# Sixteen double places for the expert weights, and the second memory projection unsplit between the router's steps

## What was changed

The expert ring gets 16 places of two blocks each: six in the activation buffer, one in the buffer h, six over the weight stream's buffers (three over the raw ring, three over the split halves), two more in the activation buffer and two in x. A load now moves two blocks. The eight mem2 tiles leave the split stream: they are loaded as four double pieces through the expert ring and multiplied unsplit, five of them in the router's steps and three behind the expert down products 1 to 3, and their value halves are transposed in the router's steps and not behind the experts. The norm of the memory is no longer split. The split stream stops at the last tile of "memo" and starts again with "gdnin": its first six tiles are loaded behind the last expert load, and its first two splits follow the expert stage.

```diff
-RING_X = 14
+RING_X = 16
+MEM2_ORDER = (2, 3, 6, 7, 0, 1, 4, 5)
...
-        RING_TILES = (24, 26, 20, 22, 4, 6, 12, 14, 16, 18, 0, 2, 8, 10)
-        slot_of = lambda s: AF[:, RING_TILES[s]:RING_TILES[s] + 2, :].rearrange("p k s -> p (k s)")
+        af_place = lambda k: AF[:, k:k + 4, :].rearrange("p k s -> p (k s)")
+        w_place = lambda k: W_PLACES[:, k:k + 2, :].rearrange("p k s -> p (k s)")
+        RING_PLACES = (af_place(24), af_place(20), H[:, 4:8, :].rearrange("p k s -> p (k s)"), af_place(4), af_place(12),
+                       af_place(16), w_place(0), w_place(2), w_place(4), w_place(6), w_place(8), w_place(10),
+                       af_place(0), af_place(8), X[:, 0:4, :].rearrange("p k s -> p (k s)"),
+                       X[:, 4:8, :].rearrange("p k s -> p (k s)"))
+        FIRST_RAW, FIRST_SPLIT = 6, 9
...
-        PIECES_OF = {"gate": range(4), "down": range(4, 6), "extra": range(6), "turn": ()}
-        queue = []
+        PIECES_OF = {"gate": range(2), "down": range(2, 3), "extra": range(3), "turn": (), "memory": ()}
+        queue = [("m", 0), ("m", 1)]
         for kind, b in macros:
             queue += [(b, p) for p in PIECES_OF[kind]]
+            if kind == "memory" and b % 2:
+                queue.append(("m", b // 2))
...
-                waits = {0: lambda: wait_products(sp, "memkv"), 4: lambda: wait_products(sp, "memq"),
-                         8: lambda: need(sp, *cross.last), 10: lambda: wait_products(sp, "memo")}
+                first = {0: lambda: wait_products(sp, "memkv"), 2: lambda: need(sp, *n_cross.ready(KT - 1)),
+                         3: lambda: wait_products(sp, "memq"), 5: lambda: need(sp, *cross.last),
+                         6: lambda: sp.wait_ge(low_ready, MEMO_END - RING + 2),
+                         7: lambda: sp.wait_ge(low_ready, MEMO_END - RING + 4),
+                         8: lambda: sp.wait_ge(low_ready, MEMO_END), 9: lambda: wait_products(sp, "memo"),
+                         14: lambda: need(sp, "rows_pe", (1, QT - 1))}
...
+        def first_tiles(sp):
+            for t in range(MEMO_END, MEMO_END + RING):
+                sp.wait_ge(piece_done, place_free(FIRST_RAW + t % RING // 2))
+                load_tile(sp, t)
...
+        def mem2_product(pe, i, k0, k1):
+            if k0 == 0:
+                wait_piece(pe, "m", i // 2)
+                if i >= 2:
+                    pe.wait_ge(mem2_taken, taken_by(i - 2))
+            w = slot_of(place_of["m", i // 2] % RING_X)
+            for k in range(k0, k1):
+                if i == 0:
+                    need(pe, "norm_dve", ("mem2", "h", k))
+                at_ = 1024 * (i % 2) + k * P
+                last = pe.matmul(ps_lin[i % 2][:, 0:NMEM], w[:, at_:at_ + P], mem2_in[:, k, :], start=(k == 0),
+                                 stop=(k == KT - 1), skip_group_check=True)
+            if k1 == KT:
+                last.then_inc(piece_done if i % 2 else mem2_done, 1)
...
+        fl += [logits_of(KT - 1), rows_turn(1, range(QT)), mem2_stop((0, 0, KT), (1, 0, KT)),
+               On(tensor=ranks_tensor, scalar=router_scalar, vector=router_vector),
+               mem2_stop((2, 0, KT), ("turn", 0), (3, 0, KT // 2)), On(tensor=ids_tensor),
+               mem2_stop((3, KT // 2, KT), (4, 0, KT), ("turn", 1))]
...
+        fl += [On(scalar=splits_free), Prime(MEMO_END), Prime(MEMO_END + 1)]
...
-            for r in range(8):
+            for r in range(3):
                 load_piece(sp, r)
-            for t in range(BASE["memo"] + 6, BASE["memo"] + 8):
+            for t in range(BASE["memo"] + 6, MEMO_END):
                 load_tile(sp, t)
-            for r in range(8, 10):
-                load_piece(sp, r)
-            for t in range(BASE["mem2"], BASE["mem2"] + 6):
-                load_tile(sp, t)
-            for r in range(10, RING_X):
+            for r in range(3, FIRST_SPLIT):
                 load_piece(sp, r)
             need(sp, "route_dve", "rstd")
...
+            for r in range(FIRST_SPLIT, RING_X):
+                load_piece(sp, r)
             moe_sync(sp)
-            for t in range(BASE["mem2"] + 14, N_TILES):
+            first_tiles(sp)
+            for t in range(MEMO_END + RING, N_TILES):
                 load_tile(sp, t)
```

More of the change, by code:

```diff
@@ L98 @@
           ("memkv", 8, KT, P, NMEM), ("memq", 4, KT, P, S), ("memo", KT, 4, P, S),
-          ("mem2", 8, KT, P, NMEM),
           ("gdnin", 26, KT, P, S), ("out0", KT, KT, P, S)]
@@ L168, in program @@
         AF, _ = place("split_acts_as_f32", [P, 32, S], F32, ar_at)
-        WRAW, _ = place("w_raw", [P, RING, 1024], F32)
+        WRAW, w_at = place("w_raw", [P, RING, 1024], F32)
         WH, _ = place("w_high", [P, SPLIT, 1024], F32R)
         WL, _ = place("w_low", [P, SPLIT, 1024], F32R)
+        W_PLACES, _ = place("w_places", [P, RING + 2 * SPLIT, 1024], F32, w_at)
         H, h_at = place("h", [P, 8, S], F32)
@@ L244, in program @@
         AHEAD = SPLIT - 1
+        MEMO_END = BASE["memo"] + KT
         scores_read = []
@@ L307, in scalar_tile @@
                 t = self.base + j
-                if t + AHEAD < N_TILES:
+                if t + AHEAD < N_TILES and not t < MEMO_END <= t + AHEAD:
                     split_high(act, t + AHEAD)
@@ L1620, in program @@
         fl.append(s_cross)
-        mh2 = HR[:, 0:4, :].rearrange("p k (a s) -> p (k a) s", a=2)
-        ml2 = HR[:, 4:8, :].rearrange("p k (a s) -> p (k a) s", a=2)
+        mem2_in = H[:, 0:4, :].rearrange("p k (a s) -> p (k a) s", a=2)
         n_mem2 = Norm("mem2", KT, NMEM, lambda k: raw1[:, k, :], lambda k: vec("ln_mem", k),
-                      lambda k: raw1[:, k, :], lambda k: mh2[:, k, :], lambda k: ml2[:, k, :],
+                      lambda k: mem2_in[:, k, :], None, None,
                       lambda e: (load_waits(e, "mem2"), need(e, *s_cross.ready(3))))
@@ L1629, in program @@
         k2 = lambda l: G[:, 20 + l, :].rearrange("p (c m) -> p c m", c=2)
-        v2f = lambda l: G[:, l, :].rearrange("p (c m) -> p c m", c=2)
+        v2f = lambda l: SC[:, l, :].rearrange("p (c m) -> p c m", c=2)
         v2 = lambda l: G[:, 22 + l, :].rearrange("p (t f) -> p t f", t=2)
@@ L1861, in program @@
         fl.append(Linear("memo", hi, lo, s_cross.ready, None, add_to_x, beside=memo_beside))
-        fl += [logits_of(KT - 1), rows_turn(1, range(QT)), On(tensor=ranks_tensor, scalar=router_scalar,
-                                                            vector=router_vector), On(tensor=ids_tensor)]
         msem = lambda n: ctx.enter_context(nc.semaphore(n))
         x_load = [msem(f"x_load{s}") for s in range(RING_X)]
-        extra_load = [msem(f"extra_load{p}") for p in range(6)]
+        extra_load = [msem(f"extra_load{p}") for p in range(3)]
+        mem2_done, mem2_taken = msem("mem2_done"), msem("mem2_taken")
         piece_done, extra_free = msem("piece_done"), msem("extra_free")
@@ L1889, in program @@
         ps_gu, ps_y = ps_s, (ps_o, ps_m)
-        RING_TILES = (24, 26, 20, 22, 4, 6, 12, 14, 16, 18, 0, 2, 8, 10)
-        slot_of = lambda s: AF[:, RING_TILES[s]:RING_TILES[s] + 2, :].rearrange("p k s -> p (k s)")
+        af_place = lambda k: AF[:, k:k + 4, :].rearrange("p k s -> p (k s)")
[5 more added lines that the diff above has]
+        FIRST_RAW, FIRST_SPLIT = 6, 9
+        slot_of = lambda s: RING_PLACES[s]
+        halves_of = lambda s: slot_of(s).rearrange("p (c n) -> p c n", c=2)
         macros = []
@@ L1897, in program @@
                 macros.append(("down", b - 1))
+                if 5 <= b + 3 < 8:
+                    macros.append(("memory", b + 3))
             macros.append(("turn", b))
@@ L1920, in wait_place @@
             if r < RING_X:
-                waits = {0: lambda: wait_products(sp, "memkv"), 4: lambda: wait_products(sp, "memq"),
-                         8: lambda: need(sp, *cross.last), 10: lambda: wait_products(sp, "memo")}
-                if r in waits:
-                    waits[r]()
+                first = {0: lambda: wait_products(sp, "memkv"), 2: lambda: need(sp, *n_cross.ready(KT - 1)),
[4 more added lines that the diff above has]
+                         14: lambda: need(sp, "rows_pe", (1, QT - 1))}
+                if r in first:
+                    first[r]()
             elif queue[r - RING_X][0] is None:
-                sp.wait_ge(extra_free, 6 * extras + queue[r - RING_X][1] + 1)
+                sp.wait_ge(extra_free, 3 * extras + queue[r - RING_X][1] + 1)
             else:
@@ L1932, in load_piece @@
             wait_place(sp, r, extras)
-            sp.dma_start(slot_of(r % RING_X), a["w_experts"][b, p]).then_inc(x_load[r % RING_X], 16)
+            source = (a["w_mem2"][MEM2_ORDER[2 * p]:MEM2_ORDER[2 * p] + 2] if b == "m" else
+                      a["w_experts"][b, 2 * p:2 * p + 2])
+            sp.dma_start(halves_of(r % RING_X), source.rearrange("c p n -> p c n")).then_inc(x_load[r % RING_X], 16)
         def n_extra(eng):
@@ L1940, in load_extra @@
             cnt = n_extra(sp)
```

(118 more changed lines are left out.)

## The computation

```python
def first_block(...):
    ...
    x = x + _memory_cross_attention(...)
    x = x + _hierarchical_moe(_rms_norm(x, norm_ffn_g[l]), w_group_router[l], b_group_router[l],
                              w_expert_router[l], b_expert_router[l],
                              w_expert_gate[l], w_expert_up[l], w_expert_down[l])
    return _rms_norm(x, norm_final_g)

def second_block(...):
    mem_n = rms_norm(mem, ln_mem)
    for layer in range(DEPTH_2):
        h = rms_norm(x, ln_mix[layer])
        mkv = mem_n @ w_mem_kv[layer]       # 256 x 1024 times 1024 x 512, for each of two layers
        mem_k = mkv[..., :MEM_W].reshape(b_sz, MEM_LEN, MEM_HEADS, MEM_DH)
        mem_v = mkv[..., MEM_W:].reshape(b_sz, MEM_LEN, MEM_HEADS, MEM_DH)
        ...
```

## Where the time went without the edit

| | |
|---|---|
| median of 3 runs | 2106.29 us (2103.54 to 2107.18) |
| the profiled execution | 2106.29 us, span 2104.4 us |
| TensorE matmul busy | 1933.8 us (92%) |
| VectorE busy | 1072.3 us (51%) |
| ScalarE busy | 791.5 us (38%) |
| moved by DMA | 261.10 MB, mean 124 GB/s |

### One profiled run, no edit

One profiled execution on the slowest core, in us unless ns is written; L12 is line 12 of the kernel. 1 busy time (PEld: TensorE's weight loads), 2 busy tenths in 40 slices (PEclk: granted clock), 3 DMA queues, 4 the chain that ended last, 5 costly groups with the idle time before them and its releaser, 6 DMA issues.

```text
span 2104.4 us, 25875 instructions
## 1 busy us (share of the span) xinstructions
PE 1933.8 (92%) x10042; PEld 1507.0 (72%) x10042; DVE 1072.3 (51%) x1995; ACT 791.5 (38%) x1653; POOL 118.6 (6%) x85
## 2 busy tenths in 40 slices
PE   7999988859977769999898999999999899999997
PEld 5665567656644448778897888888886688888886
DVE  6757656452211127775555543554466754434444
ACT  4455644532211126633444322222345533222222
POOL 0000000000000025010321000000000000000000
PEclk9999999979998978999999999999999999999998
DMA  5102413439999971212001233223221022322321
GB/s 191 35 11 74 121 53 115 145 131 345 411 411 408 390 293 41 71 60 72 20 2 36 91 100 100 87 94 99 92 90 41 31 84 97 101 94 92 106 87 44
DMA packets 78394, 261.10 MB, mean 124 GB/s; under 512 B 9377, under 2 KB 11681, under 8 KB 77889
## 3 DMA queue, kind: packets, MB, share of 16 engines
q1 hardware_dynamic: 68112, 231.47, 31.1%
q0 software_dynamic: 5040, 19.58, 2.9%
q10 hardware_dynamic: 5120, 8.39, 1.1%
HBM read 242.62 MB, written 16.79 MB: 123 GB/s over the span
## 4 chain that ended last, share of the span: by engine, by line
PE 69%; DMA 8%; DVE 8%; ACT 3%; issue 2%; POOL 0%; ACTq 0%; DVEq 0%; SPq 0%; POOLq 0%
PE ps_pair L283 17%; PE ps_pair L284 17%; PE ps_pair L285 17%; DMA split_acts_as_f<-w_experts 6%; PE ps_pair L1974 3%; PE ps_turn L2482 2%; PE ps_pair L2482 1%; PE ps_out L906 1%; PE ps_pair L878 1%; DMA w_raw<-w_mem 1%; ACT w_high L235 1%; PE ps_shared L1985 1%; ACT g L3269 1%; PE ps_turn L890 1%; PE ps_out L1985 1%
## 5 line engine op out<-in xcount | busy, mean ns | idle before, releaser
L283 PE MATMUL ps_pair<-split_acts,w_high 128*128 128x512 f32 (+1 forms) x1816 | 721.0, 397 | 22.5 <-DVE split_acts L612 9.8
L285 PE MATMUL ps_pair<-split_acts,w_low 128*128 128x512 f32 (+1 forms) x1816 | 705.4, 388 | 0.0
L284 PE MATMUL ps_pair<-split_acts,w_high 128*128 128x512 f32 (+1 forms) x1800 | 699.2, 388 | 0.0
L241 DVE TENSOR_TENSOR w_low<-w_raw,w_high 128x1024 fp32r<-128x1024 f32 (+5 forms) x257 | 291.9, 1136 | 306.4 <-ACT w_high L235 304.5
L283 PEld LDWEIGHTS ps_pair<-split_acts,w_high 128*128 128x128 f32 x1816 | 344.1, 189 | 103.1 <-issue 23.0
L285 PEld LDWEIGHTS ps_pair<-split_acts,w_low 128*128 128x128 f32 x1816 | 343.3, 189 | 72.0
L284 PEld LDWEIGHTS ps_pair<-split_acts,w_high 128*128 128x128 f32 x1800 | 341.5, 190 | 67.4 <-issue 1.7
L235 ACT ACTIVATE w_high<-w_raw 128x1024 fp32r<-128x1024 f32 (+5 forms) x257 | 251.5, 978 | 162.1 <-PE ps_pair L285 140.2
L1974 PE MATMUL ps_pair<-split_acts_as_f 128*64 128x256 f32 x512 | 133.9, 421 | 38.0 <-DMA split_acts_as_f<-w_experts 35.3
L1976 PE MATMUL ps_pair<-split_acts_as_f 128*64 128x256 f32 x512 | 134.3, 422 | 0.0
L1974 PEld LDWEIGHTS ps_pair<-split_acts_as_f 128*64 128x64 f32 x512 | 75.0, 152 | 75.6 <-issue 44.4
(11 more groups left out here) (500 smaller groups left out, 2346.2 us busy)
## 6 DMA issues: line engine op xcount, KB each, us to landing
split_acts_as_f<-w_experts SPq DMA_DIRECT2D x192, 512.0 KB, 14.1
w_raw<-w_gu SPq DMA_DIRECT2D x88, 512.0 KB, 3.4
w_raw<-w_down SPq DMA_DIRECT2D x32, 448.0 KB, 3.2
w_raw<-w_gdnin SPq DMA_DIRECT2D x26, 512.0 KB, 3.5
w_raw<-w_out SPq DMA_DIRECT2D x24, 512.0 KB, 3.5
rows_y<-scratch ACTq DMA_DIRECT2D x64, 128.0 KB, 5.9
w_raw<-w_down SPq DMA_DIRECT2D x16, 512.0 KB, 3.4
w_raw<-w_in SPq DMA_DIRECT2D x15, 512.0 KB, 4.3
```

The lines of the kernel that those rows point to most:

```text
L241: dve.tensor_tensor(WL[:, t % SPLIT, 0:kt * m], WRAW[:, t % RING, 0:kt * m], WH[:, t % SPLIT, 0:kt * m].bitcast(F32), ALU.subtract).then_i ...
L283: pe.matmul(out, wh[:, k, :], self.high(k), start=(n == 0), stop=False)
L284: pe.matmul(out, wh[:, k, :], self.low(k), start=False, stop=False)
L285: last = pe.matmul(out, wl[:, k, :], self.high(k), start=False, stop=(n == self.kt - 1))
```

## On the chip

Change in run time: -1.5%.

The changed kernel takes 2073.60 us (median of 4 runs, 2073.34 to 2073.98) against 2106.44 us (median of 4, 2103.54 to 2107.18): ratio 0.985, 95% interval 0.9836 to 0.9863.

What follows compares the result with a forecast made beforehand. The prediction took the expert stage to be bound by its weight transfer: 18 blocks at 1.27 us leave the saturated stretch, 23 us, with clock and first gather cancelling, so 2106 - 23 = 2083 us, range 2075 to 2093.

Steps and rivals of the forecast that it cites:

- Bound by the weights, not by TensorE: Expert stage: the transfer of its weights at 412 GB/s sets its time, and TensorE doesn't bound it.
- Six blocks behind the last expert, 7.6 us: End of the expert stage: six blocks of the next projection load behind the last expert, taking 7.6 us off the channel.
- Twelve blocks moved into the idle stretch, 15.3 us: Ahead of the expert stage: twelve more blocks (6.3 MB) load while the channel is idle, leaving the saturated stretch; 15.3 us.
- the 32 blocks of the places: Ring at the start of the expert stage: 16 double places hold 32 blocks, four of them memory blocks.
- The products fit the stops: Router: five of eight memory products, at most 3.4 us each, fit TensorE's stops of 7.58, 6.54 and 6.58 us almost without delay.
- the clock against the first gather: Router and first gather: a us or two from a clock held up cancels 2 us for a slower gather beside loads.

## Afterwards

### Why the prediction was right in its mechanism and too small

**The cause.** The expert stage is taken here from the row stores, by which SyncE writes the token rows that the experts gather, to the start of the last expert's down product. It ends when its weights have come, over one channel that runs at about 412 GB/s in most of the stage. In the kernel before this channel stood nearly empty ahead of the first expert: SyncE issued no load for 24.4 us, as its 14 places were full, and from 455 to 470 us 27 GB/s were moved. The change gives SyncE free places there, and the same window runs at 413 GB/s. The stage became 28.2 us shorter (314.35 to 286.12 us). From the row stores to the landing of the last weights on the critical chain (756.11 and 723.81 us) the kernel before moves 114.69 MB in 306.69 us and the changed one 112.77 MB in 278.46 us. At 412 GB/s these bytes take 278.4 and 273.7 us, so the time lost below that rate fell from 28.3 to 4.7 us. This is 23.6 us of the 28.2; the other 4.7 are fewer bytes. With seven of the early loads alone held back in the changed kernel until the first expert's rows were ready, the stage grew by 10.0 us, for 3.93 MB or 9.5 us of missing transfer.

**Bound by the weights, not by TensorE: right.** With 15 us of TensorE work taken out of the kernel before (two of the three products of each tile of the second memory projection), in a stretch in which TensorE was nearly always busy, the stage became 0.3 us shorter. The deeper ring was not run without the early loads that it makes room for.

**Six blocks behind the last expert, 7.6 us: right.** These are the first six tiles of the next projection, gdnin. Moved alone in the kernel before they shortened the stage by 7.7 us. The time from the last down product to the first gdnin product grew from 39.2 to 40.6 us. In the three kernels without the move it is 39.2, 38.4 and 40.1 us, in the four with it 40.6, 40.0, 39.9 and 39.6, so about 0.8 us of it may be a price of the move; these profiles don't settle so little.

**Twelve blocks moved into the idle stretch, 15.3 us: this is the step that failed; it measured 20.5 us.** So much shorter is the stage of the changed kernel than that of the kernel before with the six tiles moved (286.12 against 306.61 us); in its first 51 us 384 GB/s stand against 217, 8.52 MB or 20.7 us. The forecast counted the places of the ring as they would stand full at the start of the stage, and missed two things. Two of the 16 double places hold memory pieces that TensorE is done with in the router's stops, so they take two more loads at 456.10 and 462.60 us; with these two loads held back the stage grew by 2.3 us. And before, the channel didn't restart at once: it ran at 344 GB/s from 480 to 500 us against 397 after, 1.06 MB or 2.6 us. With the 15.3 us these make 20.2 of the 20.5 us, but the second is read off two windows and was not run alone, so how the missing 5 us divide stays open. The trace of the kernel before held the better measure: in the 51 us from its row stores on it moves 212 GB/s, so 24.8 us are lost against 412 GB/s. The changed kernel fills all but 3.5 of them. These sums agree to a few us and no closer: some of what is filled only makes up for 1.03 MB that the kernel before had moved in the 80 us ahead of its row stores (11.33 against 10.30 MB), and some of the gain lies behind the 51 us. One count was wrong without harm: the 32 blocks of the places are 26 expert and six memory blocks, and not four, but all eight memory blocks are loaded in either kernel.

**A term that was missing: the row stores come 2.5 us sooner.** The forecast had no term for the removed splits of the second memory projection, and overlooked that the first two stood on ScalarE and VectorE among the last tiles ahead of the router. With these two alone moved behind the router, the kernel before issued its row stores 2.4 us sooner (70.19 to 67.78 us behind the split of the second attention output tile).

**The products fit the stops, and the clock against the first gather: right, near the sizes, in part by luck.** Five of the eight memory products went into the stops, the times in which TensorE waits for the router's steps on VectorE; its idle times there fell from 7.58, 6.54 and 6.58 us to 0.99, 0.84 and 4.05 us. A product was put at eight matmuls of 421 ns, 3.4 us at most; it took 3.7. The trace has 16 records for it, 0.22 us apart, while 421 ns is the mean length of records that overlap: half the count at twice the time, two errors that cancel. From the row stores to the first gather it took 18.4 us before and 15.9 after, with the clock at 0.99 and not at 0.50 and the same steps on VectorE. The gather itself took 8.38 us and not 5.10, since it shares the channel with the loads; with seven of them held back it took 4.39. The two about cancel, and neither counts for the end, as the weights set it: with the seven loads held back the first expert product came 4.2 us sooner behind the row stores (24.3 against 28.5 us) and the stage still ended later.

**What is left.** The stage is 28.2 us shorter and the row stores come 2.5 us sooner, while the way from the last down product to gdnin is 1.4 us longer: 29.4 us (from unrounded figures) lie between the split of the second attention output tile and the next projection. The other 3 us of the difference between the two profiles (2104.4 to 2071.8) lie outside: 1.5 us ahead of the change and 1.6 us behind the start of gdnin. The code is the same there, and those stretches vary as much among the seven profiles (377.69 to 380.85 us ahead, 1296.1 to 1301.4 us behind), so I count them as scatter.

### What to carry to other kernels

Where a stage is bound by a transfer, count the time in which that channel is idle or below its rate ahead of the stage, in GB/s by window, and look for places in memory that are free then, the buffers of other streams included; loads that a later stage needs can go behind. A place that is used up early is a place twice, so follow the issuing engine's waits and not only the depth of the ring. A busy share of 100% on an engine doesn't make it the bound: take work away from it and see whether the end moves.

### What was not expected of the hardware

- Loads of 512 KB and of 1024 KB, queued behind one another, ran at the same 412 GB/s (500 to 520 us in both kernels). The Trainium skill, "DMA: Bandwidth & Descriptors", section "Measured (HBM→SBUF, 128 partitions, SWDGE, issued from GpSimd)", has 425 GB/s for a single transfer of 16 MB; the 412 GB/s of this trace are 3% below it.
- The first gather of rows took 8.38 us beside loads that fill the channel (413 GB/s), against 5.10 us in the kernel before and 4.39 us with seven of the loads held back.
- TensorE kept at work in the router's stops was granted 0.99 of its clock from 455 to 470 us, the 2.4 GHz level nearly throughout, where it had been at 0.50, the 1.2 GHz level. The three groups of router products behind the first stop then took 1.97 us together (451.02 to 452.99), where they had taken 3.6 us (455.19 to 458.78).
